# Feed-forward in pairs of slabs, head loads in sequence, retention's last step reordered: a four-layer decoder trunk

## The edit

The feed-forward takes slabs in pairs q: w1 makes 1024 hidden features, h1 is one buffer of eight tiles, and w2 sums eight tiles in a PSUM bank, so that VectorE adds once where it added twice. The order inside is token block by token block, and norms stand at other places in it. In the head the loads are put in sequence: the key half of the first weights has a signal of its own, and values, gates and blocks of x wait for earlier transfers. Retention's gate projection of unit 15 moves into the last step, whose parts are reordered, as are the first layer's angles and norms. In layer 0 the memory's keys come straight from the memory norm, in another place in SBUF, without a wait for the store of the memory. The convolution's input weights are cut otherwise.

```diff
-            for g in range(2):
-                for n in range(3):
-                    cols(T["conv_w_in"][j], ("cv", l, g, n), n * D + g * 512, 512, ("c_ps", g * 4 + 3, 3, n))
+            ci = T["conv_w_in"][j].rearrange("(kc p) n -> p kc n", p=128)
+            for fp in (0, 2):
+                for f2 in (fp, fp + 1):
+                    out.append((("cva", l, f2), [(ci[:, :, n * D + f2 * 256:n * D + (f2 + 1) * 256], n * KC * 256, KC, 256) for n in range(2)],
+                                ("c_ps", f2 * 2 + 1, 3, 1)))
+                    if f2 == fp:
+                        out.append((("cvb", l, fp // 2), [(ci[:, :, 2 * D + fp * 256:2 * D + (fp + 2) * 256], 0, KC, 512)], ("c_ps", fp * 2 + 3, 3, 2)))
...
-        for j2 in range(9):
-            if j2 < 8:
-                cols(T["ffn_w1"][l], ("f1", l, j2), j2 * 512, 512, ("f1_ps", l, j2, 3, 3))
-            if j2 > 0:
-                out.append((("f2", l, j2 - 1), [(w2[:, (j2 - 1) * 4:j2 * 4, :], 0, 4, D)], ("f2_ps", l, j2 - 1, 7, 3)))
+        for q in range(4):
+            for i in range(2):
+                cols(T["ffn_w1"][l], ("f1", l, q * 2 + i), (q * 2 + i) * 512, 512, ("f1_ps", l, q, 3, i * 4 + 3))
+            for i in range(2):
+                c0 = (q * 2 + i) * 4
+                out.append((("f2", l, q * 2 + i), [(w2[:, c0:c0 + 4, :], 0, 4, D)], ("f2_ps", l, q, 3, 7)))
...
+        if key == ("rv", 0, 0):
+            P.sig["x_in0"].wait_ge(pool)
+            P.sig["x_inb"].wait_ge(pool)
+        if key == ("rg", 0, 0):
+            landed(P, pool, ("rqk", 0, 0))
...
+            if key == ("rqk", 0, 0) and eoff:
+                P.sig["k_in"].then_inc(pool.dma_start(out=dst, in_=src), by=16)
+            else:
+                P.wl[s].then_inc(pool.dma_start(out=dst, in_=src), key, by=16)
...
-        B = dict(memT=P.sb(tag + "memT", R0, (KC, MEM), F32), kT=P.sb(tag + "kT", R0, (KC, MEM), BF16),
+        B = dict(memT=P.sb(tag + "memT", R0, (KC, MEM), F32), kT=P.sb(tag + "kT", R1, (KC, MEM), BF16),
...
-    return dict(h1=[P.sb("f_h0", R2, (4, S), BF16), P.sb("f_h1", R3, (4, S), BF16)],
+    return dict(h1=P.sb("f_h", R2, (KC, S), BF16),
...
-        pool = "mix" if tag[0] == "mix" or tag[1] % 3 == 0 else "pv"
+        pool = "proj" if tag[0] == "mix" or (tag[1] % 3 == 0 and tb < 3) else "pv"
...
-    def w2(self, l, j, mi, tb):
+            ins = pe.matmul(pb, lhsT=wv[:, k, csl(mi % 4)], rhs=P.XN[:, k, tsl(tb)], start=(k == 0), stop=(k == KC - 1))
+        g["f1_ps"].then_inc(ins, l, q, tb, mi)
+
+    def w2(self, l, q, tb, m):
         P, pe, g, B = self.P, self.e, self.g, self.P.ffn
-        landed(P, pe, ("f2", l, j))
-        wv = slot_view(P, ("f2", l, j), 4, D)
-        pb = P.ps.take(pe, "all", g["add"], "f2", l, j, mi, tb)
-        for k in range(4):
-            g["h1"].wait_ge(pe, l, j, k, tb)
-            ins = pe.matmul(pb, lhsT=wv[:, k, csl(mi)], rhs=B["h1"][j % 2][:, k, tsl(tb)], start=(k == 0), stop=(k == 3))
-        g["f2_ps"].then_inc(ins, l, j, mi, tb)
+        pb = P.ps.take(pe, "all", g["add"], "f2", l, q, tb, m)
+        for k in range(KC):
+            landed(P, pe, ("f2", l, q * 2 + k // 4))
+            wv = slot_view(P, ("f2", l, q * 2 + k // 4), 4, D)
+            g["h1"].wait_ge(pe, l, q, tb, k)
+            ins = pe.matmul(pb, lhsT=wv[:, k % 4, csl(m)], rhs=B["h1"][:, k, tsl(tb)], start=(k == 0), stop=(k == KC - 1))
+        g["f2_ps"].then_inc(ins, l, q, tb, m)
...
-        if l == 0:
-            g["mi_out"].wait_ge(act)
...
+        if q:
+            g["f2_ps"].wait_ge(act, l, q - 1, tb, 7)
+        g["h1"].then_inc(act.activation(out=B["h1"][:, mi, tsl(tb)], in_=r, func=AF.Square), l, q, tb, mi)
...
-    def xn(self, tag, tb):
+    def xn(self, tag, tb, c0=0, c1=KC):
         P, dve, g = self.P, self.e, self.g
         g["inv"].wait_ge(dve, tag, tb)
         gname, gi = {"mix": ("g_mix", tag[1] * KC), "ffn": ("g_ffn", tag[1] * KC), "fin": ("g_final", 0)}[tag[0]]
-        for c in range(KC):
+        for c in range(c0, c1):
...
+                g["memn"].then_inc(dve.scalar_tensor_tensor(out=B["memn"][:, c, :], in0=B["memT"][:, c, :], scalar=P.col("g_mem", c), in1=B["minv"],
+                                                            op0=ALU.mult, op1=ALU.mult), l, c)
+            for c in range(KC):
                 g["mi"].then_inc(dve.tensor_tensor(out=B["memT"][:, c, :], in0=B["memT"][:, c, :], in1=B["minv"], op=ALU.mult), c)
-            g["mi"].wait_ge(dve, 7)
-        else:
-            g["mem_in"].wait_ge(dve, l)
+            return
...
+    E.kzc(l, 0)
     drive_proj(E, l, 0, 0)
+    if l == 0:
+        E.angles(l, 1)
     for c4 in range(4):
         E.vproj(l, 0, c4, "rv")
     if l == 0:
+        E.trig(l, 1)
         norm_a(E, mix, 1)
     else:
         norm_b(E, mix, 3)
@@ -1302,18 +1333,11 @@
         E.vproj(l, 0, c4, "rg")
     if l == 0:
         norm_b(E, mix, 1)
-        E.angles(l, 1)
-        E.trig(l, 1)
-    E.kzc(l, 0)
     for u in range(15):
         n, t = u + 1, u - 1
         E.ktr(l, u)
         if t >= 0:
             E.on(l, t)
-        if l == 0 and u < 2:
-            norm_a(E, mix, u + 2)
-        if u == 14:
-            norm_a(E, xa, 0)
         E.vproj(l, n, 0, "rv")
         E.sco(l, u, 0)
         E.vproj(l, n, 1, "rv")
@@ -1325,19 +1349,20 @@
         E.out(l, u, 0)
         E.sco(l, u, 2)
         drive_proj(E, l, n, 0)
-        if l == 0 and u == 0:
-            E.angles(l, 2)
-            E.trig(l, 2)
         E.state(l, u, 1)
         E.out(l, u, 1)
         E.sco(l, u, 3)
         E.stat(l, u, 0)
-        if l == 0 and u < 2:
-            norm_b(E, mix, u + 2)
         if u == 14:
-            norm_b(E, xa, 0)
+            norm_a(E, xa, 0)
+        if l == 0 and u == 0:
+            E.angles(l, 2)
         E.vproj(l, n, 2, "rv")
         E.vproj(l, n, 3, "rv")
+        if l == 0 and u < 2:
+            norm_a(E, mix, u + 2)
+        if l == 0 and u == 0:
+            E.trig(l, 2)
         if t >= 0:
             E.gotr(l, t, 0)
         E.stat(l, u, 1)
@@ -1347,59 +1372,72 @@
             E.gotr(l, t, 1)
         if l == 0 and u == 0:
             E.angles(l, 3)
-            E.trig(l, 3)
-        E.vproj(l, n, 0, "rg")
+        if u < 14:
+            E.vproj(l, n, 0, "rg")
         if t >= 0:
             E.rwo(l, t, 0, 4)
-        E.vproj(l, n, 1, "rg")
+        if u < 14:
+            E.vproj(l, n, 1, "rg")
         E.stat(l, u, 2)
+        if l == 0 and u == 0:
+            E.trig(l, 3)
+        if l == 0 and u < 2:
+            norm_b(E, mix, u + 2)
         if t >= 0:
             E.rwo(l, t, 4, 8)
         E.state(l, u, 3)
         E.out(l, u, 3)
         E.kzc(l, n)
         E.stat(l, u, 3)
-        E.vproj(l, n, 2, "rg")
+        if u < 14:
+            E.vproj(l, n, 2, "rg")
         E.gn(l, u)
-        E.vproj(l, n, 3, "rg")
+        if u < 14:
+            E.vproj(l, n, 3, "rg")
+    norm_b(E, xa, 0)
+    E.ktr(l, 15)
+    E.on(l, 14)
+    E.vproj(l, 15, 0, "rg")
+    E.sco(l, 15, 0)
+    E.vproj(l, 15, 1, "rg")
+    E.sco(l, 15, 1)
+    E.go(l, 14)
+    E.state(l, 15, 0)
+    E.out(l, 15, 0)
+    E.sco(l, 15, 2)
+    E.vproj(l, 15, 2, "rg")
+    E.gotr(l, 14, 0)
+    E.stat(l, 15, 0)
+    E.state(l, 15, 1)
+    E.out(l, 15, 1)
+    E.sco(l, 15, 3)
+    E.vproj(l, 15, 3, "rg")
     if l == 0:
         E.mem_sq(l)
-    E.ktr(l, 15)
-    E.on(l, 14)
+    E.gotr(l, 14, 1)
     norm_a(E, xa, 1)
-    E.sco(l, 15, 0)
-    E.state(l, 15, 0)
-    E.out(l, 15, 0)
-    E.sco(l, 15, 1)
+    E.rwo(l, 14, 0, 4)
+    E.stat(l, 15, 1)
+    E.state(l, 15, 2)
+    E.out(l, 15, 2)
     if l == 0:
         E.mem_ss(l)
         E.mem_inv(l)
-    E.go(l, 14)
-    E.gotr(l, 14, 0)
-    E.state(l, 15, 1)
-    E.out(l, 15, 1)
-    E.gotr(l, 14, 1)
-    E.sco(l, 15, 2)
-    E.memnorm(l)
-    E.rwo(l, 14, 0, 4)
-    E.state(l, 15, 2)
-    E.out(l, 15, 2)
-    E.sco(l, 15, 3)
-    E.stat(l, 15, 0)
-    E.stat(l, 15, 1)
-    E.rwo(l, 14, 4, 8)
+    E.rwo(l, 14, 4, 6)
+    E.stat(l, 15, 2)
     E.state(l, 15, 3)
     E.out(l, 15, 3)
+    E.memnorm(l)
+    E.rwo(l, 14, 6, 8)
     norm_b(E, xa, 1)
-    E.stat(l, 15, 2)
     E.stat(l, 15, 3)
     E.gn(l, 15)
     for m in range(4):
         E.mk(l, m)
-    norm_a(E, xa, 2)
     E.on(l, 15)
     for m in range(4, KC):
         E.mk(l, m)
+    norm_a(E, xa, 2)
     E.go(l, 15)
     for m in range(KC):
...
-            norm_a(E, ffn, (n - 9) // 4)
+            E.sq(ffn, (n - 9) // 4)
         if n >= 10 and (n - 10) % 4 == 0:
-            norm_b(E, ffn, (n - 10) // 4)
+            E.ss(ffn, (n - 10) // 4)
+            E.inv(ffn, (n - 10) // 4)
+            E.xn(ffn, (n - 10) // 4, 0, 4)
+        if n >= 11 and (n - 11) % 4 == 0:
+            E.xn(ffn, (n - 11) // 4, 4, 8)
     norm_a(E, ffn, 3)
 
 
 def drive_ffn(E, l):
     ffn = ("ffn", l)
     nxt = ("mix", l + 1) if l + 1 < DEPTH else ("fin", DEPTH)
-    for tb in range(3):
-        for mi in range(4):
-            E.w1(l, 0, mi, tb)
-        if tb == 0:
-            norm_b(E, ffn, 3)
```

(153 more changed lines are left out.)

## The computation

```python
def memory_cross_attention(xn, mem_n, w_q, w_kv, w_o):
    ...
    s = jnp.einsum('bshd,bmhd->bhsm', q, k).astype(jnp.float32) * (XA_DH ** -0.5)
    p = jax.nn.softmax(s, axis=-1).astype(v.dtype)
    o = jnp.einsum('bhsm,bmhd->bshd', p, v).reshape(B, S, XA_HEADS * XA_DH)
    return o @ w_o

def sq_relu_mlp(xn, w1, w2):
    return jnp.square(jax.nn.relu(xn @ w1)) @ w2

    h = x
    for i in range(DEPTH):
        hn = rms_norm(h, norm_mix_g[i])
        ...
        # kind 0 retention_mixer, 1 gmlp_mixer, 2 short_conv_mixer
        h = h + mix
        h = h + memory_cross_attention(rms_norm(h, norm_xa_g[i]), rms_norm(mem, norm_mem_g[i]),
                                       xa_w_q[i], xa_w_kv[i], xa_w_o[i])
        h = h + sq_relu_mlp(rms_norm(h, norm_ffn_g[i]), ffn_w1[i], ffn_w2[i])
    return rms_norm(h, norm_f_g)
```

## Baseline

| | |
|---|---|
| Time, median of 3 runs | 4596.92 us (4578.37 to 4813.6) |
| The profiled execution's own time; its span | 4576.41 us; 4574.8 us |
| TensorE (PE) busy | 4328.8 us (95%) |
| VectorE (DVE) busy | 2456.4 us (54%) |
| ScalarE (ACT) busy | 1786.8 us (39%) |
| TensorE busy in the first 50 us, the next 50 us | 19.61 us, 32.45 us |
| DMA share in the first 50 us | 1.01 |
| TensorE busy from 1000 to 1060 us (a feed-forward) | 60.00 us |
| TensorE busy from 4550 to 4575 us | 7.48 us |
| Granted clock, slowest and fastest core | 0.983, 0.984 |

### Its profile

How to read it: one execution, slowest core, us unless ns; L and a number is a source line. 1 busy time by engine, 2 the same in 40 slices (tenths; PEclk the granted TensorE clock), 3 DMA queues, 4 the chain that set the end, 5 groups by cost and what they waited for, 6 DMA issues and landing times.

```text
span 4574.8 us, 65599 instructions; the slowest of 8 cores (4564.2 to 4574.8 us)
## 1 busy us (share of the span) xinstructions
PE 4328.8 (95%) x22092; PEld 2034.9 (44%) x22092; DVE 2456.4 (54%) x4698; ACT 1786.8 (39%) x2879; POOL 168.1 (4%) x188
## 2 busy tenths in 40 slices
PE   5999979999989999999999999999999998899997
PEld 2444444444434445444444454444444444444443
DVE  5666666333457263633447666333566666653435
ACT  3444445433332131453332225433244444453333
POOL 0000000000000001000000010000000000000000
PEclk8999989999999999999999999999999999999999
DMA  6232252132235648403221171222213222502212
GB/s 152 42 52 39 36 93 38 22 42 42 38 49 62 87 61 103 68 2 46 39 45 19 28 111 19 40 38 38 37 24 56 42 52 50 85 1 37 38 28 74
DMA packets 212562, 225.75 MB, mean 49 GB/s; under 512 B 53776, under 2 KB 169744, under 8 KB 211728
## 3 DMA queue, kind: packets, MB, share of 16 engines
q0 software_dynamic: 195456, 180.37, 27.8%
q1 hardware_dynamic: 16784, 41.19, 2.7%
HBM read 390.36 MB, written 11.53 MB: 88 GB/s over the span
## 4 chain that ended last, share of the span: by engine, by line
PE 81%; DVE 9%; ACT 4%; issue 4%; DMA 1%; DVEq 0%; ACTq 0%; POOL 0%; POOLq 0%
PE ps L629 19%; PE ps L639 18%; PE ps L476 6%; PE ps L541 5%; PE ps L465 4%; PE ps L707 4%; PE ps L619 4%; PE ps L650 4%; PE ps L679 3%; PE ps L689 3%; PE ps L601 3%; DVE xn L982 2%; PE ps L660 1%; PE ps L446 1%; DVE ra_A L1037 1%
## 5 line engine op out<-in xcount | busy, mean ns | idle before, releaser
L989 DVE TENSOR_TENSOR hT<-ps,hT 128x512 f32<-128x512 f32 x1472 | 1006.9, 690 | 1364.4 <-PE ps L639 886.0
L639 PE MATMUL ps<-f_h,w 128*128 128x512 bf16 x4096 | 896.5, 381 | 1.0 <-ACT inv L747 1.0
L629 PE MATMUL ps<-xn,w 128*128 128x512 bf16 x4096 | 889.3, 379 | 3.1 <-ACT inv L747 3.1
L881 ACT ACTIVATE f_r<-ps 128x512 f32<-128x512 f32 x512 | 305.5, 597 | 863.0 <-PE ps L629 861.6
L639 PEld LDWEIGHTS ps<-f_h,w 128*128 128x128 bf16 x4096 | 402.4, 98 | 488.8 <-issue 10.5
L629 PEld LDWEIGHTS ps<-xn,w 128*128 128x128 bf16 x4096 | 400.4, 98 | 487.0 <-issue 4.3
L476 PE MATMUL ps<-w,xn 128*128 128x512 bf16 x2048 | 485.4, 387 | 8.5 <-DMA w<-ret_w_in 4.9
L887 ACT ACTIVATE f_h<-f_r 128x512 bf16<-128x512 f32 x512 | 322.7, 630 | 50.3 <-ACT f_r L881 2.3
L731 ACT ACTIVATE sq<-hT 128x4096 bf16<-128x4096 f32 x51 | 184.3, 3614 | 355.9 <-DVE hT L989 353.6
L476 PEld LDWEIGHTS ps<-w,xn 128*128 128x128 bf16 x2048 | 197.2, 99 | 233.6 <-issue 28.4
L619 PE MATMUL ps<-x_pT,x_VW 128*128 128x512 bf16 x1024 | 234.1, 383 | 19.0 <-DVE hT L989 10.5
(11 more groups left out here) (149 smaller groups left out, 3923.8 us busy)
## 6 DMA issues: line engine op xcount, KB each, us to landing
w<-ffn_w POOLq DMA_DIRECT2D x64, 1024.0 KB, 9.4
w<-gmlp_w_in POOLq DMA_DIRECT2D x24, 1024.0 KB, 9.8
w<-ret_w_in POOLq DMA_DIRECT2D x16, 1024.0 KB, 12.8
w<-xa_w_kv POOLq DMA_DIRECT2D x16, 1024.0 KB, 10.7
ra_cs<-cs_scr SPq DMA_DIRECT2D x28, 512.0 KB, 3.3
w<-gmlp_w_out POOLq DMA_DIRECT2D x16, 768.0 KB, 9.2
hT<-xT SPq DMA_DIRECT2D x8, 1024.0 KB, 14.2
w<-ret_w_in POOLq DMA_DIRECT2D x16, 512.0 KB, 9.1
```

Source lines behind the costliest of these rows:

```text
L629: ins = pe.matmul(pb, lhsT=wv[:, k, csl(mi)], rhs=P.XN[:, k, tsl(tb)], start=(k == 0), stop=(k == KC - 1))
L639: ins = pe.matmul(pb, lhsT=wv[:, k, csl(mi)], rhs=B["h1"][j % 2][:, k, tsl(tb)], start=(k == 0), stop=(k == 3))
L989: g["add"].then_inc(dve.tensor_tensor(out=dst, in0=P.ps.at(g["add"], *key), in1=dst, op=ALU.add), *key)
```

## Expected

TensorE was taken as the bound, 4328.8 of 4574.8 us busy, leaving some 246 us idle to win. Terms 15 + 10 + 10 + 10 + 12 + 5 = 62 us off some 4585 gave 4523 us, range 4490 to 4570.

## Timing with the edit

The changed kernel takes 4473.93 us (median of 4 runs, 4473.39 to 4475.74). Some executions of the kernel before and of the experiments were disturbed by a lower clock on one die; comparisons leave them out, and where too few others remained for an interval, single times are given.

A forecast was written before the change was run, and what follows sets the result against it.

The forecast's parts named there:

- The feed-forward's bulk is free of waits: In the two feed-forward loops: 512 fewer VectorE additions, 353 us, remove no matmul and almost no wait; gain 0 us.
- The waits of the full norms, 12 us: Full norms' matmuls wait 23.1 us for squares behind eight scalings; half-rate scalings and an earlier norm win about 12.
- the tail, 5 us: At the kernel's end: 5 us won for the same reason as at the full norms, scalings ahead of additions.
- The head's loads in sequence, 15 us: In the head: value weights, landing at 47.6 us, come some 15 us earlier when loaded in sequence; 15 us net.
- Score bank 10: Row-sum matmuls wait 20.0 us for retention's score bank; other banks and later norms should win about 10 us.
- key matmuls 10: Key matmuls wait 11.9 us for ScalarE's copy, tied to the memory's store; fold and new place win about 10.
- gate projections 10: Gate projections kept for retention's last step fill gaps there: 5 us in each of two layers, 10 in all.
- The rival, slots freed late by pairs: Paired slabs delay each layer's first loads: fifteen waits of 6 us, 90 us, kernel about 4613 us; no separate chance given.

## Looking back

### Why the prediction was wrong

**The main cause.** The change made the kernel 2.5% faster (4473.9 us; 103.0 us less in the traces' spans), where a gain of 62 us, to 4523, was forecast with a range of 4490 to 4570. The measured outcome comes mainly from the end of each feed-forward. With the new feed-forward alone put into the old kernel it took 4511.7 and 4513.8 us, beside 4574.5 to 4579.5: about 65 us. In the last slab each token block ends with the next layer's norm, and from one norm's sums to the next runs a loop over TensorE, ScalarE and VectorE: inverse root, eight scalings 5.39 us, an addition, squares 3.62. Before, this loop took 14.0 and 15.1 us at layer 1's end while TensorE had 32 + 8 matmuls for it, so it waited 5.2 and 3.5 us; at the other layers' ends such waits were 1.0 to 4.6 us. With slabs in pairs the loop isn't shorter, 15.0 us, but TensorE has 64 + 8 matmuls beside it, 15.5 us, and with one addition where two would be needed VectorE keeps the loop within them, so TensorE waits no more.

**What of this is the additions, what the longer block.** With everything changed but two additions per output tile again the kernel took 4502.3 us in its fastest run, 28 more than with one: sixteen additions (9.65 us) and eight scalings (5.39) nearly fill VectorE, and a block takes 17.6 us in place of 15.5. With one addition, but the norm before the last output tile instead of in the middle, it took 4487 to 4492 us, some 15 more. With both, two additions and the late norm, it took 4506 and 4509 us in its two fastest runs, 33 more. So the additions are worth 28 us with the norm in the middle and 19 with it late, and additions and place together 33. What is left of the 65 us, about 32, goes to the longer block between two norms; that is worked out by difference, as no run lengthened the block alone.

**The feed-forward's bulk is free of waits: right.** Of 351 us of additions taken from VectorE, nothing came back there: up to the last first-layer matmul the four feed-forwards took 1556.6 us before and 1561.1 after, and 1561.1 with two additions again.

**The waits of the full norms, 12 us, and the tail, 5 us: the step that failed most.** The forecast had it that the eight scalings (5.39 us in a row, not the 6.0 it took) stand ahead of the additions, and that fewer additions and an earlier norm take away 12 of 23.1 us of waits for squares. The place was right, and the size wrong by a factor of nearly four: 17 against the 65 us of the feed-forward alone. Three things were missing. First, the block between two norms becomes twice as long, which the forecast didn't consider and which covers the whole loop. Second, there were not 23.1 us of waits at the layers' ends but 39.7, with those for additions (16.6), and all but 1.1 went; idle time within the four feed-forwards fell from 40.9 to 8.7 us. Third, each wait was followed by slow matmuls: over the 24 us around the waits at layer 1's end the granted clock was 0.79, eight sum matmuls took 3.57 us instead of 1.89, and for equal work the busy time of the four feed-forwards fell by 14.0 us, that of the whole kernel by 28.1. Over the same place in the changed kernel the granted clock is 1.00. The tail alone fell by 5.3 us, as forecast.

```profile
2443.00:2467.00 24.00, 15.96 (x53) 6.28 (x54) 14.43 (x24) 9.87 (x6) 0.00 (x0) 0.79 0.00 0
```

The Trainium skill, page TensorE: Matmul & The Clock Gate, section Wait — 56ns, not 53.3ns?, gives 426.7 ns from start to start for 512 columns at 1.2 GHz and 215.7 at 2.4. The trace agrees: the weight loads after the wait start 0.42 us apart, and in the changed kernel 72 matmuls take 15.5 us, 216 ns each.

**Cross-attention, not in the sum at all: 25.1 us.** The forecast put nothing on this stage and gave no reason. The norm for the feed-forward was split into two halves in neighbouring steps. With it whole again the kernel took 4494.4 and 4496.7 us, 21 to 23 more, and the cross-attention stretches were back from 559.4 to 585.5 us. Eight scalings in a row held up what stood behind them on VectorE: the small softmax scalings that TensorE's transposes wait for (21.4 us of such waits before, 9.9 after) and additions that the next matmuls wait for (10.5 before, none after).

**The head's loads in sequence, 15 us: failed.** The head with its first two units fell by 13.9 us, which looks like the 15 forecast, but that is luck. With the loads started at once again one run took 4479.3 us, 5 more, with the second unit even 2 us earlier (88.4 against 90.4). What landed at 47.6 us in the old kernel were the gate weights; the matmuls with the value weights had begun at 34.8 us. In sequence the gates' matmuls began at 39.3 instead of 47.8 us, and TensorE then waited 10.6 us before the second block's row sums instead; the wait before the first matmul fell only from 19.4 to 15.9 us, and the first transpose moved only from 59.0 to 57.8 us. Between 60 and 92 us waits of 8.1 and 8.9 us went away. The first was for a scaled copy of the keys on ScalarE, which now stands ahead of the angles. The second was the row sums' wait for the score bank, to which they no longer go. Their new places and the new order of angles and norms remain as the cause; no run undid any of them alone. The Trainium skill, page DMA: Bandwidth & Descriptors, section Issuing engines are not separate DMA queues, says that transfers of all engines end up on the same 16 DMA engines and interleave. The trace agrees in so far as their mean busy share up to the first transpose, with loads of SyncE and GpSimd under way, is 1.02 before and 0.97 after.

**Score bank 10, key matmuls 10, gate projections 10: oversized.** The row sums' four waits for the score bank went, 12.6 of their 20.0 us within the head's 13.9 and 3.7 at each of retention's two ends. There the stretches fell by 0.5 us in layer 0 and 5.6 in layer 3. Head and ends together make 20.0 us, where 45 were forecast for the loads and these three. At the ends the waits moved: the score matmuls now wait 9.6 us for the score bank themselves where it was 3.7. The 11.9 us taken for key matmuls were a wait of the matmuls of the memory's values until ScalarE had copied the keys; it is 9.6 us after. The store of the memory didn't hold it: nearly half of it, 5.6 us, was in layer 3, where no copy waited for a store, and in layer 0 ScalarE's first copy began 1.3 us after the first key matmul. A wait's length in the list was taken as a gain, without asking what would end last once it was gone. These parts are read from the two traces alone.

**The rival, slots freed late by pairs, didn't appear:** no wait for a feed-forward weight is in the changed kernel's list.

### What to carry to other kernels

Where a norm closes each block, add up the loop from one norm's sums to the next over all engines, and compare it with TensorE's work in one block: an engine that is idle half the time on average can set the pace in just that stretch. A longer block covers that loop, and fewer evacuations per output keep VectorE's share of it short. Long runs of operations, cut in halves, let short ones through that TensorE waits for. Count a TensorE wait with the slow matmuls behind it: here 74.9 us less idle time brought 28.1 us more. And a wait taken from the list is a gain only up to what ends second.

### What was not expected of the hardware

Short waits cost clock here: gaps of 5.2 and 3.5 us within 15 us had stretches at half clock around each, 0.79 over 24 us. Yet in the kernel with two additions, gaps of 0.7 and 1.0 us in every block left the granted clock there at 1.00. One more thing stood out, in the slowest core of the profiled run with two additions, first cross-attention, which that kernel shares with the changed one:

```profile
668.40:823.80 155.40, 151.43 (x730) 68.62 (x729) 92.55 (x195) 70.38 (x154) 2.38 (x3) 0.86 0.16 26
```

The same stretch took 139.5 us on another core of that run, at 0.99. TensorE was idle for 4.0 us in it (155.40 - 151.43), less than the 6.4 on the other core. Nor was it the half clock that came with waits: from 668 to 774 us the granted clock was 0.81, with TensorE busy for 105.1 of the 106.0 us, and from 776 to 806 us it was 1.00. What lowered it stays open.
